# Waits, load order and operation order in the opening and the retention rotation of a hybrid decoder layer

**Profiler page.** How to read it: one execution, slowest core, us unless ns; L and a number is a source line. 1 busy time by engine, 2 the same in 40 slices (tenths; PEclk the granted TensorE clock), 3 DMA queues, 4 the chain that set the end, 5 groups by cost and what they waited for, 6 DMA issues and landing times.

```text
span 287.8 us, 4402 instructions
## 1 busy us (share of the span) xinstructions
PE 280.0 (97%) x1506; PEld 239.7 (83%) x1506; DVE 201.7 (70%) x416; ACT 143.1 (50%) x305; POOL 66.1 (23%) x121
## 2 busy tenths in 40 slices
PE   8999999999999999999999999999999999999992
PEld 7998788888888788888888788888888888888891
DVE  3875879999999999999947545658734733763342
ACT  5887656526455224584357452583444563351230
POOL 1028822222200078766400102021020020000211
PEclk9999999999999999999999999999999999999997
DMA  7998404220422043052212220302200407311113
GB/s 268 410 365 336 147 3 146 73 68 8 146 74 75 20 146 110 18 146 75 75 48 98 75 73 0 122 26 74 76 0 2 146 0 260 107 36 36 75 78 142
DMA packets 13989, 30.10 MB, mean 105 GB/s; under 512 B 1168, under 2 KB 1680, under 8 KB 13968
## 3 DMA queue, kind: packets, MB, share of 16 engines
q1 hardware_dynamic: 13392, 29.04, 30.4%
q10 hardware_dynamic: 576, 0.79, 0.7%
HBM read 27.73 MB, written 2.10 MB: 104 GB/s over the span
## 4 chain that ended last, share of the span: by engine, by line
PE 65%; DVE 20%; issue 3%; POOL 1%; ACT 1%; POOLq 0%; DVEq 0%
PE bank L447 16%; PE bank L449 15%; PE bank L448 15%; PE bank L498 6%; DVE keys L1095 6%; DVE top L1093 5%; DVE w_lo L994 3%; PE bank L512 3%; DVE keys L1080 2%; PE bank L528 2%; PE bank L527 2%; DVE k_stack L1056 2%; PE bank L537 1%; PE bank L559 1%; PE bank L572 1%
## 5 line engine op out<-in xcount | busy, mean ns | idle before, releaser
L447 PE MATMUL bank<-w_hi,xT_hi 128*128 128x512 f32 (+1 forms) x296 | 116.5, 394 | 0.5 <-DVE w_lo L994 0.5
L449 PE MATMUL bank<-w_hi,xT_lo 128*128 128x512 f32 (+1 forms) x296 | 114.0, 385 | 0.0
L448 PE MATMUL bank<-w_lo,xT_hi 128*128 128x512 f32 (+1 forms) x296 | 113.8, 385 | 0.0
L447 PEld LDWEIGHTS bank<-w_hi,xT_hi 128*128 128x128 f32 x296 | 55.7, 188 | 11.6 <-DVE w_lo L994 1.2
L449 PEld LDWEIGHTS bank<-w_hi,xT_lo 128*128 128x128 f32 x296 | 55.6, 188 | 11.5
L448 PEld LDWEIGHTS bank<-w_lo,xT_hi 128*128 128x128 f32 x296 | 55.8, 188 | 9.8
L994 DVE TENSOR_TENSOR w_lo<-w_raw,w_hi 128x1024 fp32r<-128x1024 f32 x36 | 45.1, 1273 | 13.9 <-ACT w_hi L629 13.6
L629 ACT ACTIVATE w_hi<-w_raw 128x1024 fp32r<-128x1024 f32 x36 | 37.5, 1055 | 5.2 <-PE bank L449 3.4
L749 ACT ACTIVATE work<-work,small 128x128 f32<-128x128 f32 (+3 forms) x32 | 17.7, 555 | 31.8 <-DVE small L1118 31.7
L1093 DVE MAX8 top<-keys 128x8 f32<-128x256 f32 (+2 forms) x48 | 26.9, 560 | 1.3
L932 POOL TENSOR_TENSOR th<-zt,tab 128x64 f32<-128x64 f32 (+1 forms) x24 | 12.6, 523 | 60.0 <-ACT zt L678 56.4
(11 more groups left out here) (130 smaller groups left out, 370.9 us busy)
## 6 DMA issues: line engine op xcount, KB each, us to landing
w_raw<-in_w_in SPq DMA_DIRECT2D x28, 512.0 KB, 4.2
w_raw<-in_w_out SPq DMA_DIRECT2D x8, 512.0 KB, 3.7
retT<-in_x SPq DMA_DIRECT2D x8, 256.0 KB, 3.8
x_h<-in_first SPq DMA_DIRECT2D x2, 836.0 KB, 8.1
out<-x_h SPq DMA_DIRECT2D x4, 320.0 KB, 2.5
mix<-in_first SPq DMA_DIRECT2D x3, 418.0 KB, 5.2
v_ret<-in_x SPq DMA_DIRECT2D x2, 512.0 KB, 11.5
v_att<-in_x SPq DMA_DIRECT2D x2, 512.0 KB, 5.8
```

What stands on the lines that cost most here:

```text
L447: pe.matmul(o, xh, hi[:, kk, c0:c0 + w], start=first, stop=False)
L448: pe.matmul(o, xh, lo[:, kk, c0:c0 + w], start=False, stop=False)
L449: mm = pe.matmul(o, xl, hi[:, kk, c0:c0 + w], start=False, stop=last)
```

**Timings so far.**

- time, median of 3: 289.73 us
- the profiled execution, time / span: 289.56 / 287.8 us
- TensorE matmul busy: 280.0 us, 97%
- TensorE weight load busy: 239.7 us, 83%
- VectorE busy: 201.7 us, 70%
- ScalarE busy: 143.1 us, 50%
- GpSimd busy: 66.1 us, 23%
- mean granted TensorE clock: 0.994

**Computes.**

```python
u = rms_norm(h, norm_gain[layer])
z = einsum('bsd,de->bse', u, w_in[layer])          # one projection, 11 slices
q_a, k_a, q_i, k_i = rotary(...)                   # attention and indexer, first 16 of 64 dims
# indexer: score = sum_h w[t,h] * relu(q_idx . k_idx); top 128 causal keys of each query
y_a = dsa_attention(q_a, k_a, v_a, q_i, k_i, w_i, topk) * silu(g_a)
q_r, k_r = rotary(...)                             # retention, all 64 dims
#   kv = einsum('bnjhd,hj,bnjhe->bnhde', kf, zeta, vf)   # per chunk of 128 tokens
y_r = retention(q_r, k_r, v_r) * silu(g_r)
h = h + einsum('bse,ed->bsd', concat([y_a, y_r]), w_out[layer])
return rms_norm(h, final_gain)
```

**Change tried.** Six things change. In the first chunk the hi·lo and lo·hi products of a k tile become one group behind both waits. The rows of tile 3 are loaded before unit 6 instead of last but one. VectorE squares tile 3, right behind tile 1, and splits unit 6 before the first two scalings instead of after them. `x_rstd(1)` runs between the halves of the first pair's rotation. The semaphore `kz_done` is gone: `rope_done` of a retention tile is now raised by the kz product, not by the rotation's addition.

```diff
             load_rows(1)
+            load_rows(3)
             load_unit(QS + 2)
...
             load_rows(2)
-            load_rows(3)
...
                 pe.wait_ge(xlo_done, k + 1)
-                for m in range(MT):
-                    pe.matmul(z_bank(m)[:, 0:IDX_W], xT_lo[:, k, m * P:(m + 1) * P], split_unit(w_hi, u)[:, kk, :],
-                              start=False, stop=False)
                 if u < BY_K and kk == 0:
                     pe.wait_ge(wlo_first[u], 1)
                 else:
                     pe.wait_ge(wlo_done, u + 1)
                 for m in range(MT):
-                    mm = pe.matmul(z_bank(m)[:, 0:IDX_W], xT_hi[:, k, m * P:(m + 1) * P], split_unit(w_lo, u)[:, kk, :],
-                                   start=False, stop=False)
+                    o, t = z_bank(m)[:, 0:IDX_W], slice(m * P, (m + 1) * P)
+                    pe.matmul(o, xT_hi[:, k, t], split_unit(w_lo, u)[:, kk, :], start=False, stop=False)
+                    mm = pe.matmul(o, xT_lo[:, k, t], split_unit(w_hi, u)[:, kk, :], start=False, stop=False)
                 return mm
...
             def ret_kv(n):
                 pe.wait_ge(st_evac, n + 1)
-                pe.wait_ge(kz_done, n + 1)
...
-                    if i >= 3 * MT + 2:
-                        act.wait_ge(kz_done, i - 3 * MT - 1)
...
             split_hi(QS + 3)
             square_x(2)
-            square_x(3)
...
             def x_rstd(pair):
-                pool.wait_ge(sq_act, 2 * pair + 1)
-                pool.wait_ge(sq_dve, 1)
+                pool.wait_ge(sq_even, pair + 1)
+                pool.wait_ge(sq_odd, pair + 1)
...
                 for s in range(2):
+                    if s == 1 and pair == 0:
+                        x_rstd(1)
...
                 pool.tensor_tensor(z[:, :, :, 0:2 * ROPE_HALF], ta, tb, ALU.add).then_inc(rope_done, 2)
-                if pair == 0:
-                    x_rstd(1)
...
                 add = pool.tensor_tensor(z, ta, tb, ALU.add)
-                add.then_inc(rope_done, 1)
                 if c in (1, 2):
+                    add.then_inc(rope_done, 1)
                     continue
-                pool.wait_ge(rope_done, i + 1)
+                last = chain(add)
+                pool.wait_ge(rope_step, last)
                 pool.tensor_tensor(kz[:, m, :].rearrange("p (h d) -> p h d", h=RH), z4[:, RH:2 * RH, :],
                                    T("zeta").rearrange("p (h d) -> p h d", d=1).broadcast_to([P, RH, RQK]),
-                                   ALU.mult).then_inc(kz_done, 1)
+                                   ALU.mult).then_inc(rope_done, 1)
...
             square_x(1)
+            square_x(3)
+            split_lo(QS + 2)
             scale_z(0)
             scale_z(1)
-            split_lo(QS + 2)
             split_lo(QS + 3)
```

More of the change, by code:

```diff
@@ L264, in hymba_layer @@
         wlo_first = [sem(f"wlo_first{u}") for u in range(BY_K)]
-        sq_act, sq_dve, rstd_done, hrstd_done = sems("sq_act sq_dve rstd_done hrstd_done")
+        sq_even, sq_odd, rstd_done, hrstd_done = sems("sq_even sq_odd rstd_done hrstd_done")
         whi_done, wlo_done, w_used, proj_done, z_done, z_scaled = sems(
             "whi_done wlo_done w_used proj_done z_done z_scaled")
-        rope_step, rope_done, t_done, t_evac, kz_done, qx_done = sems("rope_step rope_done t_done t_evac kz_done qx_done")
+        rope_step, rope_done, t_done, t_evac, qx_done = sems("rope_step rope_done t_done t_evac qx_done")
         idx_lo_done, idx_mm, relu_done, score_step, round_step, mask_done = sems(
@@ L636, in square_x @@
                 if m:
-                    act.wait_ge(sq_act, m - 1)
+                    act.wait_ge(sq_even, 1)
                 act.activation(squares[0], x_rows[m], ACT.Square, scale=D_MODEL ** -0.5,
-                               accum_out=ssq[:, m:m + 1]).then_inc(sq_act, 1)
+                               accum_out=ssq[:, m:m + 1]).then_inc(sq_even, 1)
             act.wait_ge(ident_done, 1)
@@ L1005, in square_x @@
                 dve.wait_ge(rows_in[m], 16)
+                if m > 1:
+                    dve.wait_ge(sq_odd, 1)
                 dve.tensor_tensor_reduce(out=squares[1], in0=x_rows[m], in1=x_rows[m], scale=1.0 / D_MODEL,
-                                         scalar=0.0, op0=ALU.mult, op1=ALU.add, accum_out=ssq[:, m:m + 1]).then_inc(sq_dve, 1)
+                                         scalar=0.0, op0=ALU.mult, op1=ALU.add, accum_out=ssq[:, m:m + 1]).then_inc(sq_odd, 1)
             def scale_z(m):
```

**Estimate beforehand.** The prediction took TensorE to bound the kernel (records fill 97% of the span). It summed -0.45 us (opening) and +0.9 us (kz stall) to +0.45, put at +0.4, for 290.1 us; range 289.1 to 290.7.

**Outcome.** Change in run time: +0.67%.

The changed kernel takes 291.75 us (median of 6 runs, 291.40 to 292.17) against 289.83 us before, run beside it: a ratio of 1.0067, 95% interval 1.0054 to 1.0081. That is 1.9 us slower, and above the range of the prediction. The profiled execution after took 291.78 us with a span of 290.0, against 289.56 and 287.8.

The account below looks back on a forecast made before the run.

Parts of the forecast that it names:

- Joining the two product groups makes TensorE slip by 0.45 us: Opening: second product group waits for w's low part (6.20) instead of x's (5.80); the 0.25 us stand absorbs half.
- The index chain gains 0.45 us: Opening: second scaling from 26.90 to about 26.0, GpSimd's last rotation ends about 31.3, TensorE arrives near 31.4 instead of 31.96.
- VectorE's top-k chain carries the opening's gain or loss to 98.8 us: Between opening and late split: VectorE's chain sets the pace and carries the opening's some 0.45 us gain to 98.8.
- The kz product costs 0.9 us: Fourth retention tile: transposes, begun at 132.01 before, now wait for kz, ending at 132.94; about 0.9 us of stall.
- the forecast's way to a faster kernel: Fourth retention tile: VectorE's split moves off kz (0.61 us alone), the stall vanishes, 289.1 us; chance of faster 0.15.
- its worst case: Opening and fourth retention tile: the front gains nothing and the kz stall comes whole, 290.6 us; chance of slower 0.40.

**Why the prediction was wrong.**

**The cause of the result.** The kernel became 1.9 us slower for two reasons. The larger is the order of the loads: the rows of tile 3 of x (512 KB) were put ahead of weight unit 6 (`load_unit(QS + 2)` in the diff), which then landed at 20.9 us instead of 18.5. That move alone, made in the kernel before, gave a ratio of 1.0048 (1.0029 to 1.0066), and put the index logits (the indexer's scores on TensorE, from which VectorE's top-k chain starts) 1.50 us later, as against 1.58 in the whole change. The other is that the retention transposes now wait for the kz product (keys times zeta, on GpSimd): with kz off their count the ratio fell from 1.0067 to 1.0033; the trace lost 0.95 us up to those transposes, of which 0.77 us lasted. With row 3's load and square back in their places and all else changed, the logits came only 0.14 us late and the 1.00 us stand for kz was what was left (1.0042, 1.0024 to 1.0061).

**Joining the two product groups makes TensorE slip by 0.45 us, and a later wait takes up half: the wait was right, the slip smaller.** The joined products stood 0.67 us behind the group before them instead of 0.19, as forecast. But TensorE's first group had begun 0.30 us sooner in that trace (4.76 against 5.06; the first load took 3.2 us to land instead of 3.5), so that by the next k tile it was only 0.17 us late. With row 3 back nothing of it was left at unit 6 (22.40 against 22.38 before): the stand of 0.25 us there absorbed it.

**The load order was not in the sum: the step that failed.** The prediction spoke of row 3's square, of its move from ScalarE to VectorE, and not of what its load pushed back; that cost stood at nothing without a reason. The row that warned was the stand of 0.25 us at 22.38 in the kernel before, for unit 6's split: that unit was already the last to be ready. ScalarE had begun it at 19.08, half a microsecond after it landed, and 512 KB at the roughly 400 GB/s of that stretch take 1.3 us by estimate. With the load moved, ScalarE waited 1.50 us for the unit and took up its other work behind it, VectorE's split came late, and so did the split of unit 7: TensorE stood 0.93 and 0.58 us.

**The index chain gains 0.45 us: wrong, it lost 1.58.** The forecast was that the first scaling slips 1.4 us, the second comes sooner (at 26.0 us), and TensorE gets the last index rotation sooner. The first stood behind a split that waited for ScalarE, and began at 23.15 instead of 20.43, 2.7 us later; the second began at 27.20. TensorE then stood 0.77 us for GpSimd's first rotation, and reached the transposes behind the last one (ended 32.83) at 33.09 without a stand: its own stands had become the longer path. With the scalings put first again, the 0.77 us stand went and the logits came 0.59 us sooner. With unit 6 on time and the square on ScalarE, the second scaling did come sooner, at 26.36 against 26.90, but to no gain: the rsqrt in the middle of the first rotation waited 0.87 us for a square, that rotation ended at 27.81 against 25.35, and the last one at 31.96 against 31.81. What VectorE's square of row 3 would bring with unit 6 on time was not tried.

**VectorE's top-k chain carries the opening's gain or loss to 98.8 us: right, with the other sign.** The logits came 1.58 us late, and VectorE's split that TensorE waits for near 98.8 us came 1.53 us late. The stand of 0.93 us there absorbs nothing, since TensorE's arrival and that split move together; it was 0.92 to 0.93 in all six traces.

**The kz product costs 0.9 us: right at the wait, 0.77 of it lasted.** The stand measured 1.00 us, and without it the transposes began 0.95 us sooner; but their loads took 0.42 us behind the stand and 0.58 without one, which gave part of it back. The addition ended at 132.67 in the kernel after, and kz ran from 132.76 for 1.69 us, beside a VectorE split of 1.21 us from 132.75. The three earlier kz products took 0.61 us in the kernel before, and in the kernel after TensorE showed no stand for them. The split did not move off kz, which was the forecast's way to a faster kernel. The Trainium skill's page "SBUF — State Buffer" (section "Who interferes with whom") says that a VectorE operation with two SBUF inputs contends with a GpSimd operation that reads SBUF, that the ports they share are under an exclusive lock, and that the order of issue decides which of them blocks; the trace agrees, 1.69 us beside the split, which had started 0.01 us earlier, against 0.61 alone.

**The sum.** It was -0.45 + 0.9, put at +0.4, for a time of 290.1 us; measured are +1.5 and +0.77 in the trace, where the span grew by 2.2 us, and 291.75 us. The range ended at 290.7 because its worst case let the opening gain nothing; a loss there had no place in it.

**What to carry to other kernels.**

When a transfer is moved up in a queue, price it first for the transfers it overtakes: find the first engine that waits for one of them and see how much slack that wait had. A stand, however short, on the thing that is pushed back (here 0.25 us) says that there is none. When two semaphore counts are merged, the early waiter inherits the later of the two producers; compare that producer's end, at its contended length, with the waiter's start.

**What the runs showed that was not expected.**

- Moving 512 KB ahead of unit 6 delayed it by 2.4 us, not by the 1.3 us that they take at 400 GB/s. The loads landed 1.3 us apart before it (14.5, 15.8, 17.1 and 18.4 us), then unit 6 at 20.9. It was not settled why; unit 7 (issued at 16.06) and the small early table were under way in that time too, and the 48 KB table took 12.2 us to land before and 13.7 after.
- The issue of unit 6's load took SyncE's queue 1.29 us in the kernel after and 0.47 before, although it began at about 6 us in both. In the three other kernels with row 3 ahead of it the issue began at 6.3, 6.6 and 6.9 us and took 1.26, 0.84 and 1.53 us, and the unit landed at 21.1, 20.9 and 20.8 us. So among these four neither its start nor its length shows in the landing; with 0.47 us and row 3 ahead there is no trace.
- TensorE's clock had no part: the mean granted clock was 0.994 before and 0.996 after.
